# Rotation tables started earlier on GpSimd, VectorE's work around the recurrence reordered, page numbers read into registers ahead of time

### What does this kernel compute?

```python
for i in range(DEPTH):
    if i % 2 == 0:
        mp, c1, c2, c3 = ab_mixer(rmsnorm(hp, g_norm_ab[j]), pos_p, s0, None, *wts)
        ms, d1, d2, d3 = ab_mixer(rmsnorm(hs, g_norm_ab[j]), pos_s, state_gla[j],
                                  (cache_ckv[j], cache_kpe[j], page_table), *wts)
    else:
        mp, c1, c2 = s5_mixer(rmsnorm(hp, g_norm_c[j]), z0, z0, *wts)
        ms, d1, d2 = s5_mixer(rmsnorm(hs, g_norm_c[j]), state_s5_re[j], state_s5_im[j], *wts)
    hp = hp + mp
    hs = hs + ms
    hp = hp + channel_mixer(hp, g_norm_mlp[i], w_up[i], w_down[i])
    ...
    hp = hp + per_layer_embedding(hp, p_prompt[i], g_norm_ple[i], w_ple_gate[i], w_ple_proj[i])
```

### What does the change do?

GpSimd starts the rotation tables once the MLP of layer 0 is done, and waits for the copies of C and zeroes the area just ahead of step n = 8. TensorE turns two blocks of B (with `keep_busy` between) before it shifts the inputs, not after. VectorE makes `vmask` after pair 19 and not before the states, the sum `crossed` ahead of head 2's states, and the first `scaled_scores` (8 products, a maximum, a small maximum) around pair 25 and not after head 2. GpSimd and SyncE read the numbers of all late value pages into registers long before they are used.

```diff
--- before.py
+++ after.py
@@ -638,7 +638,7 @@
         def value_pages(eng, page, which, done):
 
             for n in which:
-                eng.dma_start(value_page(n)[:, 0:256], ins["ckv"][bass.ds(page(n), 1)].rearrange("o p n -> (o p) n")).then_inc(done, 16)
+                eng.dma_start(value_page(n)[:, 0:256], ins["ckv"][bass.ds(page[n] if isinstance(page, dict) else page(n), 1)].rearrange("o p n -> (o p) n")).then_inc(done, 16)
 
         def blocks_of(i, j=None):
 
@@ -690,14 +690,16 @@
                 if POOL_GROUPS <= u + POOL_GROUPS - RING < NG:
                     kpe_pages(sp, page, u + POOL_GROUPS - RING, kpe_more_in)
             sp.wait_ge(main_ready, g.of[("gr", GH - 1)][2])
-            page_pairs(0, NP)
+            page_pairs(0, 4)
+            numbers = {n: page(n) for n in (*first_dealt[1], *second_dealt[1])}
+            page_pairs(4, NP)
             sp.wait_ge(gmix_ready, GH)
             for i, c in su_turns(GH - 1):
                 copied(sp, ("su", i, c))
-            value_pages(sp, page, first_dealt[1], values_first[1])
-            value_pages(sp, page, second_dealt[1][:-1], values_second[1])
+            value_pages(sp, numbers, first_dealt[1], values_first[1])
+            value_pages(sp, numbers, second_dealt[1][:-1], values_second[1])
             sp.wait_ge(s0_out[3], 16)
-            value_pages(sp, page, second_dealt[1][-1:], values_second[1])
+            value_pages(sp, numbers, second_dealt[1][-1:], values_second[1])
             sp.wait_ge(side_ready, g.of[("kb", NP - 1)][2])
             weights(first, first + 1)
             sp.wait_ge(values_second[0], 16 * len(second_dealt[0]))
@@ -750,6 +752,7 @@
                 pool.memset(v[:, :, 256:257], 1.0).then_inc(value_ones, 1)
             value_pages(pool, page, range(EARLY), values_early)
 
+            numbers = {n: page(n) for n in (*first_dealt[0], *second_dealt[0])}
             pool.wait_ge(main_ready, g.of[("att", H - 1)][2])
             for h in range(GH):
                 if h == 3:
@@ -768,10 +771,10 @@
             pool.wait_ge(gmix_ready, GH)
             for v in (cpages, late_slots):
                 pool.memset(v[:, :, 256:257], 1.0).then_inc(value_ones, 1)
-            value_pages(pool, page, first_dealt[0], values_first[0])
+            value_pages(pool, numbers, first_dealt[0], values_first[0])
             pool.wait_ge(s0_out[3], 16)
             pool.memset(last_slot[:, 256:257], 1.0).then_inc(value_ones, 1)
-            value_pages(pool, page, second_dealt[0], values_second[0])
+            value_pages(pool, numbers, second_dealt[0], values_second[0])
 
             copied(pool, "oa")
             pool.wait_ge(out_done, 16 * (2 + GH))
@@ -789,9 +792,6 @@
             for half in range(2):
                 pool.memset(rows[64 * half:64 * half + 64, :, 16 - 16 * half:32 - 16 * half], 0.0).then_inc(s5_zero, 1)
             pool.wait_ge(s5_zero, 3)
-            pool.wait_ge(c_copied, 20)
-            pool.memset(arena[:, to0:to0 + SB * 128], 0.0).then_inc(toep_zero, 1)
-
             for i in range(8):
                 pool.wait_ge(main_ready, g.of[("down", 0, i, 3)][2])
             step = [0]
@@ -821,6 +821,10 @@
             link(pool.memset(rsin[:, :, 0:1], 0.0))
             n, at = 1, 1
             while n < JP:
+                if n == 8:
+                    pool.wait_ge(c_copied, 20)
+                    pool.memset(arena[:, to0:to0 + SB * 128], 0.0).then_inc(toep_zero, 1)
+                    pool.wait_ge(toep_zero, 1)
                 pr, pi = (bc(x.unsqueeze(2), [P, SB, n]) for x in power[at])
                 a, b = (rt[i][:, 0:SB * n].rearrange("p (s n) -> p s n", n=n) for i in range(2))
                 for out, cr, ci, op in ((rcos, pr, pi, ALU.subtract), (rsin, pi, pr, ALU.add)):
@@ -1427,11 +1431,11 @@
                 for _ in range(times):
                     pe.matmul(ps, ident, h3[:, 0], start=True, stop=True, skip_group_check=True)
 
-            for i in range(3):
-                shifted(i)
             b_turned(12)
             keep_busy(bank(("BT", 13))[:, 0:T], 3)
             b_turned(13)
+            for i in range(3):
+                shifted(i)
             sumsq_part(3, 7)
             b_turned(14)
             b_turned(15)
@@ -2250,18 +2254,17 @@
                                 bc(cst("tri").unsqueeze(1), [P, 2, P]), ALU.mult).then_inc(bank_of(("gatt", h)), 1)
                 rows = slice(TN * h, TN * h + TN)
                 V.tensor_tensor(attm[rows, h, TP:T], ps[rows, TP:T], cst("tri4")[rows], ALU.mult).then_inc(bank_of(("gatt", h)), 1)
-            V.tensor_tensor(vmask, bc(gv[:, 2, 0:GD].unsqueeze(1), [P, NS, GD]), bc(cst("seqmask").unsqueeze(2), [P, NS, GD]), ALU.mult).then_inc(vmask_ready, 1)
             for c in range(2):
                 four_seqs = slice(4 * c, 4 * c + 4)
                 ps = result(dve, ("cross", c))
                 V.tensor_tensor(own[:, four_seqs], ps[:, :].rearrange("p (b v) -> p b v", v=GD), bc(cst("seqmask")[:, four_seqs].unsqueeze(2), [P, 4, GD]),
                                 ALU.mult).then_inc(bank_of(("cross", c)), 1)
-            for c in range(2):
-                copied(dve, ("cross", c))
-            V.tensor_reduce(crossed, own.rearrange("p b v -> p v b"), AX.X, ALU.add).then_inc(crossed_ready, 1)
             for h in range(GH):
 
                 if h == 2:
+                    for c in range(2):
+                        copied(dve, ("cross", c))
+                    V.tensor_reduce(crossed, own.rearrange("p b v -> p v b"), AX.X, ALU.add).then_inc(crossed_ready, 1)
                     key_sums(18, 19)
                 for c in range(NCH):
                     name = ("gs", h, c % 2)
@@ -2274,6 +2277,7 @@
                         V.scalar_tensor_tensor(st[:, h, c], st[:, h, c - 1], ebl[:, h, GC * c + GC - 1:GC * c + GC], add,
                                                ALU.mult, ALU.add).then_inc(bank_of(name), 1)
             key_sums(19, 20)
+            V.tensor_tensor(vmask, bc(gv[:, 2, 0:GD].unsqueeze(1), [P, NS, GD]), bc(cst("seqmask").unsqueeze(2), [P, NS, GD]), ALU.mult).then_inc(vmask_ready, 1)
             def four(x, c):
                 return x[:, :, 4 * c:4 * c + 4]
 
@@ -2286,7 +2290,7 @@
                 kp = kpss.rearrange("p (k b) -> p k b", b=NS)
                 V.tensor_tensor(four(ss, c), four(ss, c), bc(four(kp, c).unsqueeze(3), [P, NPG, 4, H]), ALU.add).then_inc(ssq_ready, 1)
 
-            def scaled_scores(c):
+            def scaled_scores(c, between=(0, 0)):
 
                 dve.wait_ge(kfactor_ready, c + 1)
                 f = ssq.rearrange("p (k b) h -> p k b h", b=NS)
@@ -2294,6 +2298,7 @@
                     w = V.tensor_tensor(S[:, k, 4 * c:4 * c + 4].rearrange("p b (h t) -> p b h t", t=TS), S[:, k, 4 * c:4 * c + 4].rearrange("p b (h t) -> p b h t", t=TS),
                                     bc(f[:, k, 4 * c:4 * c + 4].unsqueeze(3), [P, 4, H, TS]), ALU.mult)
                 link(w)
+                key_sums(*between)
                 m = mx[:, P * c:P * c + P]
                 link(V.tensor_reduce(m, four(S, c).rearrange("p k b c -> p b c k"), AX.X, ALU.max))
                 V.tensor_tensor(m[0:TN], m[0:TN], ab("snew")[0:TN, P * c:P * c + P], ALU.max).then_inc(m_ready, 1)
@@ -2316,8 +2321,6 @@
                     grown.then_inc(bank_of(("su", i, c)), 1)
                 if h == 0:
                     key_squares(0)
-                if h == 2:
-                    scaled_scores(0)
 
             def maxima(c):
 
@@ -2346,7 +2349,9 @@
                     V.tensor_copy(olat[:, k, :, 4 * c:4 * c + 4].rearrange("p h b t -> p b h t"),
                                   ps[:, P * k:P * k + P].rearrange("p (b h t) -> p b h t", b=4, h=H)).then_inc(bank_of(f"oT{c}"), 1)
 
-            key_sums(24, 29)
+            key_sums(24, 25)
+            scaled_scores(0, (25, 26))
+            key_sums(26, 29)
             maxima(0)
             key_sums(29, 30)
             less_maxima(0)
```

### What does the profiler show before the change?

How to read it: one execution, slowest core, us unless ns; L and a number is a source line. 1 busy time by engine, 2 the same in 40 slices (tenths; PEclk the granted TensorE clock), 3 DMA queues, 4 the chain that set the end, 5 groups by cost and what they waited for, 6 DMA issues and landing times.

```text
span 998.3 us, 17683 instructions
## 1 busy us (share of the span) xinstructions
PE 957.6 (96%) x6795; PEld 880.8 (88%) x6795; DVE 632.2 (63%) x1140; ACT 473.9 (47%) x834; POOL 129.0 (13%) x220
## 2 busy tenths in 40 slices
PE   6999999989998999999999898899999999999997
PEld 6998478787886799999999776799999999999997
DVE  5653897787875479855664743756756766444454
ACT  6433566653442457643434473124755555333353
POOL 3420140000132300000003079100000000000000
PEclk9999999999989999999999999556999999999999
DMA  8570032321258634444444205000343444344431
GB/s 321 202 300 27 17 102 73 112 70 43 96 166 279 232 133 165 167 169 169 169 169 161 93 2 211 11 1 1 138 160 149 170 169 170 137 160 157 158 151 48
DMA packets 34485, 135.42 MB, mean 136 GB/s; under 512 B 5273, under 2 KB 17433, under 8 KB 21858
## 3 DMA queue, kind: packets, MB, share of 16 engines
q1 hardware_dynamic: 28370, 117.37, 32.4%
q0 software_dynamic: 6032, 16.92, 5.1%
HBM read 130.11 MB, written 4.17 MB: 135 GB/s over the span
## 4 chain that ended last, share of the span: by engine, by line
PE 73%; DVE 10%; POOL 5%; issue 5%; ACT 3%; DMA 2%; POOLq 1%; SPq 0%; DVEq 0%; ACTq 0%
PE ps L902 18%; PE ps L904 18%; PE ps L903 18%; POOL arena L805 4%; PE ps L1450 3%; DMA ring<-in_stream 2%; PE ps L1107 1%; PE ps L1458 1%; PE ps L1108 1%; PE ps L1467 1%; PE ps L1109 1%; PE ps L1466 1%; POOLq L726 1%; PE ps L1030 1%; DVE arena L2182 1%
## 5 line engine op out<-in xcount | busy, mean ns | idle before, releaser
L904 PE MATMUL ps<-a2hi_split,ring_split 128*128 128x288 f32 x512 | 150.5, 294 | 0.0
L904 PEld LDWEIGHTS ps<-a2hi_split,ring_split 128*128 128x128 f32 x512 | 96.4, 188 | 0.0
L902 PE MATMUL ps<-nhi_split,hi_split 128*128 128x288 f32 x320 | 95.1, 297 | 0.1
L904 PE MATMUL ps<-nhi_split,ring_split 128*128 128x288 f32 x320 | 94.1, 294 | 0.0
L1992 DVE TENSOR_TENSOR ring_split<-ring,hi_split 128x2048 fp32r<-128x2048 f32 x36 | 82.2, 2286 | 17.8 <-ACT hi_split L1562 17.8
L1562 ACT ACTIVATE hi_split<-ring 128x2048 fp32r<-128x2048 f32 x36 | 68.7, 1910 | 31.9 <-PE ps L904 22.7
L1107 PE MATMUL ps<-sq_split,hT_split 128*128 128x288 f32 (+1 forms) x256 | 78.5, 307 | 5.3 <-DVE pages_lo_split L2164 3.3
L902 PE MATMUL ps<-up_nhi_split,up_hi_split 128*128 128x288 f32 x256 | 76.2, 298 | 0.5 <-DVE arena L2388 0.5
L902 PE MATMUL ps<-a2hi_split,hi_split 128*128 128x288 f32 x256 | 75.8, 296 | 0.0
L1108 PE MATMUL ps<-wuk_lo_split,hT_split 128*128 128x288 f32 (+1 forms) x256 | 75.6, 295 | 0.0
L1562 ACT ACTIVATE up_hi_split<-ring 128x2048 fp32r<-128x2048 f32 x28 | 53.6, 1913 | 46.4 <-PE ps L904 44.7
(11 more groups left out here) (430 smaller groups left out, 2629.8 us busy)
## 6 DMA issues: line engine op xcount, KB each, us to landing
ring<-in_stream SPq DMA_DIRECT2D x96, 1024.0 KB, 4.9
arena<-in_ckvT SPq DMA_DIRECT2D x64, 128.0 KB, 2.1
arena<-in_ckv POOLq DMA_DIRECT2D x26, 128.0 KB, 3.0
ring<-in_ckv POOLq DMA_DIRECT2D x21, 128.0 KB, 2.4
arena<-in_wu POOLq DMA_DIRECT2D x1, 2240.0 KB, 10.0
arena<-in_ckv SPq DMA_DIRECT2D x17, 128.0 KB, 2.9
arena<-in_s POOLq DMA_DIRECT2D x4, 512.0 KB, 4.2
out_gla_s<-arena POOLq DMA_DIRECT2D x4, 512.0 KB, 3.4
```

Source lines behind the costliest of these rows:

```text
L902: pe.matmul(ps[:, 0:T], wh[:, k, col:col + P], xh, start=first and k == which[0], stop=False)
L904: mm = pe.matmul(ps[:, 0:T], wl[:, k, col:col + P], xh, start=False, stop=last and k == which[-1])
```

### What were the times without the change?

| what | number |
|---|---|
| time, median of 3 (lowest to highest) | 1000.68 us (1000.61 to 1001.48) |
| the profiled execution's own time | 1000.3 us |
| its span | 998.3 us |
| TensorE busy | 957.6 us (96%) |
| VectorE, ScalarE, GpSimd busy | 632.2, 473.9, 129.0 us |
| TensorE last matmul of the MLP of layer 0 | starts at 557.96 us |
| GpSimd: table work before the doubling step n = 8 | 578.57 to 595.48 us |
| GpSimd: table work from step n = 8 on | 595.48 to 626.31 us |
| S5 scan on TensorE, up to the first `keep_busy` in it | 626.85 to 688.37 us |
| in it, up to the first product with outputs | 626.85 to 645.81 us |
| one late value page on GpSimd | 0.54 us of issuing, 0.60 us before it |
| late value pages on SyncE | 17 in 18.43 us, from 296.69 us |

### What happened to the run time?

The kernel now needs 3.6% less time.

The changed kernel takes 965.64 us (median of four, 965.19 to 967.48) against 1001.08 us before (median of four, 1000.61 to 1004.0): a ratio of 0.9644 with a 95% interval of 0.9621 to 0.9666, or 35.4 us less. The profiled execution has a span of 963.5 us (before 998.3 us). None of these four was traced. So the 35.4 us hold against the executions in which its scan ran at half clock; against those four the change is worth some 9 to 12 us.

The account below looks back on a forecast made before the run. TensorE was taken to bound the kernel (96% busy), so only its idle time and 1.2 GHz stretches could be won back. Terms 7 + 8 + 5 = 20 us gave 1000.7 - 20 = 981 us, range 965 to 992 us.

Parts of the forecast that it names:

- the scan's opening: Ahead of the S5 scan: early tables remove TensorE's 5.02 us wait, turning B first fills 1.9 us; about 7 us.
- the recurrence: Ahead of the MLP: two VectorE waits and half clock stretches cost about 9 us, moved work returns 3.9 us; counted 5 us.
- the likeliest case: S5 scan: entered at 2.4 GHz, the clock falls again some 5 to 10 us in; 8 us gained.
- The other branch of that paragraph: S5 scan: the clock never falls, VectorE holds the pace at about 5.5 us a block; some 21 us gained.
- The first stretch alone: S5 scan before its first output: 19 us shrinks to about 11 even if the clock falls later; 8 us.
- the table work ahead of step n = 8: GpSimd from the MLP's end near 558.2 us: 16.9 us, ending near 575.1 us when the copies of C are just done.
- The 1.9 us for turning B first: TensorE at the scan's opening: turning B first fills 1.9 us of waiting before the shifts, part of the 7 us.
- Both waits named: Recurrence: TensorE waits 1.82 and 2.54 us on VectorE behind work that moves away; with half clock stretches about 9 us.
- did not starve them: Strongest way to the other side: scores among pairs starve TensorE, clock drops twice (5.7 us each); with scan losses about 1005 us.
- The price of 4 us: Recurrence: 3.9 us of moved VectorE work comes back between pairs 24 and 26, with 0.6 us to spare a pair.
- registers (0.5 us a page): Late value pages: page numbers in registers only keep the loads ahead of a TensorE that comes sooner; 0 us.
- The claim that the pages end long before the products that read them: Late value pages: they end long before the products that read them, so the registers were counted at 0 us.

### Why was the prediction right, and where it was not?

The forecast was 981 us with a range of 965 to 992 us; 965.64 us were measured. Direction and range held, the latter barely, and all three places of the gain were the named ones: the scan's opening, the scan, the recurrence. The sizes were 7, 8 and 5 us; measured were 2.5, 26.4 and 7.15 us, and 1.3 us were lost again in the MLP. That the total came out inside the range owes something to a low forecast for the scan and a high one for its opening, which partly cancel.

The main cause of the outcome: TensorE no longer stands idle for 5 us just ahead of the S5 scan, so the scan's small products run at 2.4 GHz and not at 1.2 GHz. The scan took 73.8 us at a granted clock of 0.57 before and 47.4 us at 1.00 after. With the old kernel and only this idle time filled with other products, tables as late as ever, the scan took 47.3 us and the kernel 977.94 us; with the changed kernel and only the tables late again, the wait of 5.19 us and the scan of 73.9 us came back and the kernel took 993.49 us. All eight traces fall in line: 47.3 to 47.4 us at 1.00 in the six that enter the scan without idle time, 73.8 and 73.9 us at 0.57 in the two that wait. One thing is open: four of fourteen later executions of the kernel before took 974.5 to 977.4 us, as if their scans had kept the clock (the estimate for that is about 974 us), and none was traced. Against those the change is worth some 9 to 12 us, not 35.

The step that failed, in the forecast of the scan, is "the likeliest case is that the clock falls again some 5 to 10 us in, since the small products never raised it". From products that do not raise a low clock it concluded that they would not hold a high one. They held it for all 47.3 us, with TensorE busy for 44.63 of them and single waits of at most 0.9 us. The other branch of that paragraph ("if it never falls, some 21 us") was the true one, short by 5.4 us: the scan took 26.4 us less. It counted VectorE at about 5.5 us a block; from the first output on the eight blocks took 37.2 us, 4.6 us each. The first stretch alone, up to the first product with outputs, came out as forecast: 19.0 us before and 10.2 us after. The Trainium skill, TensorE: Matmul & The Clock Gate, section "What's actually happening", says that "the default state is throttled, and activity releases the throttle". Our rows agree that an idle stretch can bring the low clock. But TensorE's records were busy for 61.45 of 61.5 us in the old scan at 1.2 GHz and released nothing, so there the measurement decides; the clock rose only when 288 column products with full 128x128 weights ran.

The opening of the scan was put at 7 us (a wait of 5.02 us gone and 1.9 us filled) and gave 2.5 us. The tables were indeed off the path (done at 608.1 us). The mis-sized term is the table work ahead of step n = 8: taken as 16.9 us, it lasted 21.5 us (552.59 to 574.1 us), since GpSimd's small products took 391 ns on average and not 288 ns. So the memset ended at 577.6 us, VectorE waited 2.12 us for it and TensorE 2.11 us, and TensorE ran two stretches at half clock, after that wait and after one of 2.69 us that ended at 565.8 us. The new wait, some 1.5 us of half clock behind it (8.96 us for work that took 7.48 us) and some 1.6 us behind the other (6.74 against 5.12 us) account, with a wait of 0.39 us that fell away, for about the missing 4.5 us; the last of these is no matter of the tables, since the kernel before had that wait too (2.65 us) and kept its clock. In the Trainium skill, GPSIMD Engine Reference, section "Specifications", the SBUF interfaces of GpSimd are said to be shared with VectorE, with contention when VectorE's instruction has two SBUF inputs. The trace agrees in kind: while VectorE multiplied 128x512 tiles from SBUF, six of GpSimd's products took 651 ns on average, and with VectorE idle ten took 314 ns; no run isolated it. The 1.9 us for turning B first do not show in the total: with that order undone alone the kernel took 966.86 us against 965.64 us, within the spread of either.

In the recurrence (GLA) the mechanism was right. Both waits named, 1.82 and 2.54 us on VectorE, lay behind the work that moved away, and with VectorE's order put back alone waits of 1.81 and 2.53 us and the half clock behind the second returned and the kernel took 972.88 us. The first scaled scores, moved in among the page pairs, did not starve them: TensorE's largest wait between 276 and 300 us is 0.54 us. The price of 4 us put on them was too high, so 5 us became 7.

That "registers (0.5 us a page) only keep the loads ahead of a TensorE that comes sooner: 0 us" was right about what they do and wrong about its worth. With the page numbers read just before each transfer again, and nothing else changed, the kernel took 971.44 us, and TensorE waited 5.77 us for value pages. The claim that the pages end long before the products that read them came from the old schedule misread: the last page was issued at 313.3 us and landed at 316.4 us, and the product that needs it began at 319.0 us. That is a slack of 2.6 us, less than the 7.15 us by which TensorE moved up. By the medians neither half of this pair works alone: 972.88 us with VectorE's order undone, 971.44 us with the early reading undone, 972.67 us with both undone.

### What carries over to other kernels?

Price a wait by what runs behind it, not by its length: in the traces, 5 us of idle ahead of a stretch of small products went with 26 us more at half clock, and eleven dummy products in the gap bought most of that back. When single executions of a kernel lie far from its median, take a trace of one of them before the gain is put down to a change. When an engine is to arrive sooner, list every input that it does not yet wait for with its slack; each slack smaller than the gain is a wait to come, and removing it belongs to the same change. Work that starts early on GpSimd is not free: ask who waits for the piece that now stands behind it.

### What did the runs show of the hardware?

The products of the scan kept a clock that they did not raise. In the scan before, 61.5 us of products without a gap stayed at 0.50: products of 71 and 72 columns, and between them five groups of products of 288 columns with 128x32 weights (8 records and 1.19 us a group, the last at 654.55 us). Then three products of 288 columns with 128x128 weights ran (6 records, 2.44 us from 688.37 us); the clock rose while they ran (0.64 from 688.37 to 690.80 us) and was 1.00 in the next 2 us. After, the same products began at 1.00 and kept it:

```profile
622.00:626.00 4.00, 4.00 (x42) 3.04 (x40) 3.97 (x11) 0.65 (x4) 0.00 (x0) 1.00 0.03 12
626.00:628.00 2.00, 2.00 (x20) 1.86 (x16) 2.00 (x6) 0.00 (x0) 0.00 (x0) 1.00 0.04 8
```

The length of a wait alone did not tell whether the clock fell. After the wait of 1.82 us that ended at 241.68 us in the kernel before, the clock was 0.50 from 243 to 245 us; with VectorE's order put back in the kernel after, the same wait of 1.81 us left it at 1.00 in the same window. In the kernel before, a wait of 2.65 us that ended at 571.57 us left it at 1.00 in the following window (572 to 576 us). In the kernel after, the same wait, 2.69 us long, was followed by 0.50:

```profile
565.77 1.88 PE L938 MATMUL ps<-pT,ring 128*128 128x288 f32 x4 [2.69 <-DVE tmp L2426]
...
565.00:567.00 2.00, 1.23 (x4) 0.89 (x5) 1.55 (x4) 0.75 (x2) 1.69 (x5) 0.81 0.00 0
567.00:569.00 2.00, 2.00 (x6) 1.41 (x5) 0.00 (x0) 1.93 (x4) 1.53 (x7) 0.50 0.00 0
```

That four of fourteen executions of the kernel before took 974.5 to 977.4 us would fit a scan that escaped the fall after the same wait of about 5 us, but there is no trace of those executions, so this stays open. The eight traces here entered the scan without idle time just ahead of it (six, clock kept) or after 5.02 or 5.19 us of it (two, clock lost); what lies between was not tried.
